# Own-token projections by head pairs: two fp32 column tiles in place of split fp32r products

## The edit

The heads go by pairs. The projections of the own tokens (qk, vz, qr) are no longer split: each is a full fp32 product with 64 stationary columns, one for each of two heads, the first written to output partitions 0 to 63, the second to 64 to 127. A block of them holds both heads' columns. The sample token leaves these products: VectorE multiplies each weight block by the sample's input column and adds over the blocks, and TensorE sums over the partitions by products with a column of ones. The scores and the softmax of a pair stand on 128 rows. The blocks of the next pair are put between the key and value blocks of this one. The ring has seven blocks. Cache rows are copied in five pieces a pair, and keys and values are stored for both heads at once.

```diff
-SLOTS = 5
+SLOTS = 7
...
-KVC_AFTER_QR = ((), (0,), (1,), (2, 3))
-
-
 def block_list():
 
-    out = []
-    for h in range(H):
-        out += [("qk", 4 * h + j) for j in range(4)]
-        out += [(k, h) for k in ("k0", "k1", "v0", "v1")]
-        if h % 2 == 0:
-            out += [("vz", 2 * h + j) for j in range(4)]
-    for i in range(4):
-        out += [("qr", 4 * i + j) for j in range(4)]
-        out += [("kvc", b) for b in KVC_AFTER_QR[i]]
+    out = [("qk", i) for i in range(8)]
+    for p in range(PAIRS):
+        a, b = 2 * p, 2 * p + 1
+        later = [("qk", 8 * p + 8 + i) for i in range(8)] if p < PAIRS - 1 else [("qr", i) for i in range(8)]
+        out += [("k0", a), ("k1", a)] + [("vz", 4 * p + i) for i in range(4)]
+        out += [("k0", b), ("k1", b)] + later[0:3]
+        out += [("v0", a), ("v1", a)] + later[3:6]
+        out += [("v0", b)] + later[6:8] + [("v1", b)]
+    out += [("qr", i) for i in range(8, 12)] + [("kvc", 0)] + [("qr", i) for i in range(12, 16)] + [("kvc", b) for b in range(1, 4)]
...
-SPLIT_KINDS = ("qk", "k0", "v0", "vz", "qr", "kvc", "zr", "ga", "gb", "a", "r", "o", "gate")
+SPLIT_KINDS = ("k0", "v0", "kvc", "zr", "ga", "gb", "a", "r", "o", "gate")
 SPLIT = [b for b in BLOCKS if b[0] in SPLIT_KINDS]
 DIRECT = [b for b in BLOCKS if b[0] not in SPLIT_KINDS]
+TILED = [b for b in BLOCKS if b[0] in ("qk", "vz", "qr")]
...
+                if last in tiled_no:
+                    sp.wait_ge(s_fma, tiled_no[last] + 1)
...
+            for s in range(2):
+                mm = pe.matmul(ps[s * OWN:(s + 1) * OWN, 7, TB + 1:TB + 2], rstd0[0:1, A2:T], ones[0:1, 0:1], start=True, stop=True)
+            mm.then_inc(s_col, 1)
+
+        def both_heads(kind, i, bank, n_k, width):
+
+            w = block_in((kind, i)).rearrange("p (k c) -> p k c", k=n_k)
+            per_group = KD // n_k
+            for kk in range(n_k):
+                k = n_k * (i % per_group) + kk
+                for s in range(2):
+                    mm = pe.matmul(ps[s * OWN:(s + 1) * OWN, bank, 0:width], u_near[:, k, OWN:2 * OWN], w[:, kk, s * width:(s + 1) * width],
+                                   start=(k == 0), stop=(k == KD - 1))
+            mm.then_inc(s_wused, 1)
+
+        def wide(kind, i):
+            both_heads(kind, i, 0, 2, CG)
+
+        def vz(i):
+            both_heads("vz", i, 0, 4, 2 * P)
+
+        def sample_columns(acc, bank, n):
+
+            for j in range(n):
+                mm = pe.matmul(ps[:, bank, 400 + j:401 + j], acc[:, j * P:(j + 1) * P], ones[:, 0:1], start=True, stop=True)
+            return mm
+
+        def sample_wide(n):
+            pe.wait_ge(*multiplied(*(("qk", 8 * n + 7) if n < PAIRS else ("qr", 8 * (n - PAIRS) + 7))))
+            sample_columns(acc_q, 1, 8).then_inc(s_scq, 1)
+
+        def sample_vz(p):
+            pe.wait_ge(*multiplied("vz", 4 * p + 3))
+            sample_columns(acc_v, 3, 4).then_inc(s_scv, 1)
...
+        def turn_wide(n):
+            pe.wait_ge(s_c, 16 * 6)
+            pe.wait_ge(s_qkn, n + 1)
+            turn_rows(qk_n, 4, s_tqk)
+
+        def scores(p):
+            pe.wait_ge(s_kev, 2 * p + 2)
+            pe.wait_ge(s_owna, p + 1)
+            if p:
+                pe.wait_ge(s_vn, p)
+                pe.wait_ge(s_oev, p)
+            for s in range(2):
+                pe.matmul(ps[s * OWN:(s + 1) * OWN, 5, 0:T], q_t[:, 0, s * OWN:(s + 1) * OWN], k_t[:, s, 0:T], start=True, stop=True)
+            for s in range(2):
+                pe.matmul(ps[s * OWN:(s + 1) * OWN, 6, 0:NG1], q_t[:, 1, s * OWN:(s + 1) * OWN], k_t[:, s, K1:K1 + NG1], start=True, stop=True)
+            pe.matmul(ps[:, 6, NG1:NG1 + ROWS].rearrange("p (s c) -> p s c", s=2), q_t[:, 2, :], k2_t[:, :, 0:OWN], start=True, stop=True).then_inc(s_sc, 1)
+
+        def probs(p):
+            pe.wait_ge(s_p, p + 1)
+            for b in range(4):
+                pe.transpose(ps[:, 7, b * P:(b + 1) * P], sc[:, b * P:(b + 1) * P], ident[:])
+            for b in range(4, 6):
+                mm = pe.transpose(ps[:, 5, (b - 4) * P:(b - 3) * P], sc[:, b * P:(b + 1) * P], ident[:])
+            mm.then_inc(s_pt, 1)
...
-        for h in range(H):
-            if h:
-                pe.wait_ge(s_owna, h)
-                pe.wait_ge(s_vzn, (h + 1) // 2)
-                pe.wait_ge(s_vzt, h // 2)
-            split_columns(ps[0:NC, 0, :], "qk", 4 * h, 4, own_parts, None if h else mean_squares)
-            if h:
-                scores(h - 1)
-                value_rows(h - 1)
-                pe.wait_ge(s_kev, h)
-            all_columns(("k0", h), 1)
-            near_columns(("k1", h), ps[:, 1, 256:256 + NG1 + 1])
-            if h == 0:
+        for i in range(8):
+            if i % 2 == 0:
+                mean_squares(i // 2)
+            wide("qk", i)
+        for p in range(PAIRS):
+            a, b = 2 * p, 2 * p + 1
+            later = [("qk", 8 * p + 8 + i) for i in range(8)] if p < PAIRS - 1 else [("qr", i) for i in range(8)]
+            if p:
+                pe.wait_ge(s_vev, 2 * p - 1)
+            all_columns(("k0", a), 1)
+            if p == 0:
                 norm_columns()
-                pe.wait_ge(s_c, 16 * 5)
-            pe.wait_ge(s_qkn, h + 1)
-            turn_rows(qk_n, s_tqk)
-            if h:
-                near_value_rows(h - 1)
-                pe.wait_ge(s_vev, h)
-            all_columns(("v0", h), 3)
-            if h % 2:
-                pe.wait_ge(s_owna, h + 1)
-                turn_rows(vz_n, s_tvz)
-            if h:
-                probs(h - 1)
-            near_columns(("v1", h), ps[:, 3, 256:256 + NG1 + 1])
-            if h:
-                values(h - 1)
-            if h % 2 == 0:
-                pe.wait_ge(s_owna, h + 1)
-                split_columns(ps[0:NC, 0, :], "vz", 2 * h, 4, own_parts)
+            else:
+                value_rows(p - 1)
+            near_columns(("k1", a), ps[:, 1, 256:256 + NG1 + 1])
+            sample_wide(p)
+            turn_wide(p)
+            if p:
+                values(p - 1)
+            pe.wait_ge(s_owna, p + 1)
+            for i in range(4):
+                vz(4 * p + i)
+            if p:
+                pe.wait_ge(s_vev, 2 * p)
+            all_columns(("k0", b), 3)
+            pe.wait_ge(s_vzn, p + 1)
+            turn_rows(vz_n, 2, s_tvz)
+            near_columns(("k1", b), ps[:, 3, 256:256 + NG1 + 1])
+            sample_vz(p)
+            pe.wait_ge(s_vzt, p + 1)
+            for blk in later[0:3]:
+                wide(*blk)
+            pe.wait_ge(s_kev, 2 * p + 1)
+            all_columns(("v0", a), 1)
+            scores(p)
+            near_columns(("v1", a), ps[:, 1, 256:256 + NG1 + 1])
+            for blk in later[3:6]:
+                wide(*blk)
+            all_columns(("v0", b), 3)
+            probs(p)
+            for blk in later[6:8]:
+                wide(*blk)
+            near_columns(("v1", b), ps[:, 3, 256:256 + NG1 + 1])
...
-                        mm = pe.matmul(out[:, j * P:(j + 1) * P], w[:, k, a:a + P], qr_t[:, 2 * h + k, :], start=(k == 0), stop=(k == 1))
+                        mm = pe.matmul(out[:, j * P:j * P + NC], w[:, k, a:a + P], qr_t[:, 2 * h + k, 0:NC], start=(k == 0), stop=(k == 1))
...
+        value_rows(PAIRS - 1)
+        turn_wide(PAIRS)
+        sample_wide(PAIRS)
+        values(PAIRS - 1)
+        pe.wait_ge(s_qr, 1)
+        for i in range(8, 12):
+            wide("qr", i)
         head_kv(0)
-        quad(("qr", 2))
-        probs(H - 1)
+        for i in range(12, 16):
+            wide("qr", i)
         head_kv(1)
-        values(H - 1)
-        quad(("qr", 3))
-        turn_ret_q(0)
-        turn_ret_q(1)
+        turn_wide(PAIRS + 1)
+        sample_wide(PAIRS + 1)
...
+        def wide_rows(n):
+            act.wait_ge(*used(*(("qk", 8 * n + 7) if n < PAIRS else ("qr", 8 * (n - PAIRS) + 7))))
+            act.activation(qk_n, ps[:, 0, :], ACT.Copy, scale=rms_rows)
+            act.drain().then_inc(s_qkn, 1)
...
+        def times_sample(kind, i):
+            n_k = 4 if kind == "vz" else 2
+            acc = acc_v if kind == "vz" else acc_q
+            group, j = divmod(i, KD // n_k)
+            if kind == "qr":
+                group += PAIRS
+            w = slot((kind, i)).rearrange("p (k c) -> p k c", k=n_k)
+            dve.wait_ge(*loaded((kind, i)))
+            if j == 0 and group:
+                dve.wait_ge(s_scv if kind == "vz" else s_scq, group)
+            for kk in range(n_k):
+                k = n_k * j + kk
+                u_k = u_near[:, k, NG1:NG1 + 1]
+                if k == 0:
+                    dve.tensor_scalar(acc[:], w[:, kk, :], u_k, None, ALU.mult)
+                else:
+                    dve.scalar_tensor_tensor(out=acc[:], in0=w[:, kk, :], scalar=u_k, in1=acc[:], op0=ALU.mult, op1=ALU.add)
+                if kk < n_k - 1:
+                    dve.drain()
+            dve.drain().then_inc(s_fma, 1)
...
+        for p in range(PAIRS):
```

(131 more changed lines are left out.)

401 lines of the change are left out of this document (170 added, 231 removed).

## The computation

```python
u = rms_norm(h, g_pre)
z = jnp.einsum('bsd,de->bse', u, w_in)                 # w_in: 2048 x 22528
qa, ka, va, za, qr, kr, vr, zr, ga, gb = jnp.split(z, split_points, axis=-1)
for g in range(3):                                     # (window, dilation) = (128,1), (512,4), (2048,16)
    o, l = dilated_band(q_g, k_g, v_g, DILATIONS[g], WINDOWS[g], slopes[g])     # 8 heads of 128
ya = combine_groups(outs, lses) * jax.nn.silu(za)
yr, r_new = retention_chunkwise(qr, kr, vr, ret_state, retention_log_decay())   # 8 heads, 256 x 256
yr = rms(yr) * g_ret * jax.nn.silu(zr)
merged = jax.nn.sigmoid(ga) * (ya @ w_a_out) + jax.nn.sigmoid(gb) * (yr @ w_r_out)
h = h + rms_norm(merged @ w_o, g_post)
h = h + jax.nn.sigmoid(h @ w_ple_gate) * (p @ w_ple_proj)
```

## Where the time went without the edit

| | us |
|---|---|
| median of 3 runs | 1246.18 |
| lowest and highest | 1242.87, 1289.91 |
| span of the profiled execution (slowest core) | 1234.9 |
| PE busy | 1104.6 (89%) |
| PEld busy (weight loads, under PE) | 771.3 (62%) |
| DVE (VectorE) busy | 717.0 (58%) |
| ACT (ScalarE) busy | 564.7 (46%) |
| moved by DMA | 295.96 MB, mean 240 GB/s |

### Profiler output for the unedited kernel

How to read it: one execution, slowest core, us unless ns; L and a number is a source line. 1 busy time by engine, 2 the same in 40 slices (tenths; PEclk the granted TensorE clock), 3 DMA queues, 4 the chain that set the end, 5 groups by cost and what they waited for, 6 DMA issues and landing times.

```text
span 1234.9 us, 18325 instructions; the slowest of 8 cores (1204.8 to 1234.9 us)
## 1 busy us (share of the span) xinstructions
PE 1104.6 (89%) x5850; PEld 771.3 (62%) x5850; DVE 717.0 (58%) x1252; ACT 564.7 (46%) x961; POOL 72.7 (6%) x118
## 2 busy tenths in 40 slices
PE   3889976999589968999999889999999999989886
PEld 1676966597559865966699665445555555455453
DVE  5727432834173517377558864417655554899786
ACT  5527321723162316365410453307655432778775
POOL 3200300002000300020000000000000000100001
PEclk9999997999889988999999979999999999999999
DMA  6999399939994988577557676506667989999983
GB/s 216 297 236 319 103 195 259 304 112 178 257 322 140 185 227 309 177 249 254 192 194 284 226 285 256 195 17 220 215 208 273 346 304 288 327 342 316 334 312 113
DMA packets 41677, 295.96 MB, mean 240 GB/s; under 512 B 5545, under 2 KB 5569, under 8 KB 9181
## 3 DMA queue, kind: packets, MB, share of 16 engines
q1 hardware_dynamic: 36384, 253.78, 62.0%
q0 software_dynamic: 5200, 41.01, 13.3%
HBM read 290.27 MB, written 26.48 MB: 256 GB/s over the span
## 4 chain that ended last, share of the span: by engine, by line
PE 61%; DMA 14%; DVE 13%; ACT 4%; issue 3%; DVEq 2%; another core or an unknown queue 2%; ACTq 1%; POOL 0%; SPq 0%; POOLq 0%
DMA weight_blocks<-w_main 14%; DVE weight_parts L916 10%; PE ps L361 9%; PE ps L362 9%; PE ps L363 9%; PE ps L598 5%; PE ps L492 5%; PE ps L609 4%; PE ps L348 4%; PE ps L347 4%; PE ps L484 3%; ACT weight_parts L705 3%; PE ps L334 2%; PE ps L586 1%
## 5 line engine op out<-in xcount | busy, mean ns | idle before, releaser
L916 DVE TENSOR_TENSOR weight_parts<-weight_blocks,weight_parts 128x512 fp32r<-128x512 f32 x752 | 515.7, 702 | 291.9 <-ACT weight_parts L705 284.8
L705 ACT ACTIVATE weight_parts<-weight_blocks 128x512 fp32r<-128x512 f32 x752 | 464.3, 630 | 435.1 <-DMA weight_blocks<-w_main 163.7
L361 PE MATMUL ps<-weight_parts,stationary_u_yr_h 128*65 128x512 f32 x384 | 157.5, 410 | 22.8 <-DVE weight_parts L916 20.5
L362 PE MATMUL ps<-weight_parts,stationary_u_yr_h 128*65 128x512 f32 x384 | 155.1, 404 | 0.0
L363 PE MATMUL ps<-weight_parts,stationary_u_yr_h 128*65 128x512 f32 x384 | 154.2, 402 | 0.0
L348 PE MATMUL ps<-scaled_input_high,weight_parts 128*128 128x258 f32 x512 | 137.3, 288 | 0.0
L347 PE MATMUL ps<-scaled_input_high,weight_parts 128*128 128x256 f32 x512 | 136.6, 287 | 0.0
L347 PEld LDWEIGHTS ps<-scaled_input_high,weight_parts 128*128 128x128 f32 x512 | 99.9, 195 | 0.0
L348 PEld LDWEIGHTS ps<-scaled_input_high,weight_parts 128*128 128x128 f32 x512 | 99.5, 194 | 0.0
L347 PE MATMUL ps<-scaled_input_low,weight_parts 128*128 128x256 f32 x256 | 75.5, 295 | 25.4 <-DVE weight_parts L916 25.4
L361 PEld LDWEIGHTS ps<-weight_parts,stationary_u_yr_h 128*65 128x65 f32 x384 | 53.5, 139 | 69.8 <-issue 39.2
(11 more groups left out here) (237 smaller groups left out, 1234.0 us busy)
## 6 DMA issues: line engine op xcount, KB each, us to landing
weight_blocks<-w_main SPq DMA_DIRECT2D x234, 1024.0 KB, 7.4
_then_absorbed_then_tail<-x_t SPq DMA_DIRECT2D x4, 1026.0 KB, 8.7
weight_blocks<-w_kvc SPq DMA_DIRECT2D x4, 1024.0 KB, 6.7
es_then_rows_then_states<-x_n POOLq DMA_DIRECT2D x4, 1024.0 KB, 9.3
es_then_rows_then_states<-cache POOLq DMA_DIRECT2D x3, 1024.0 KB, 9.2
new<-cache POOLq DMA_DIRECT2D x3, 1016.0 KB, 43.0
es_then_rows_then_states<-state POOLq DMA_DIRECT2D x1, 2048.0 KB, 8.2
rs_out<-es_then_rows_then_states POOLq DMA_DIRECT2D x4, 512.0 KB, 4.2
```

The source lines that it names most:

```text
L361: pe.matmul(out, stat(1, k), hi, start=(k == 0), stop=False)
L362: pe.matmul(out, stat(0, k), hi, start=False, stop=False)
L705: act.activation(parts[:, 0, p % PARTS, :], slot(b)[:, (p % 4) * CG:(p % 4 + 1) * CG], ACT.Copy).then_inc(s_hi, 1)
L916: dve.tensor_tensor(parts[:, 1, p % PARTS, :], slot(SPLIT[p // 4])[:, (p % 4) * CG:(p % 4 + 1) * CG], parts[:, 0, p % PARTS, :].bitcast(F3 ...
```

## On the chip

Faster: a run takes 4.3% less time than it did.

The kernel after takes 1191.67 us (median of 3 runs, 1186.42 to 1195.61), the one before 1246.18. The ratio is 0.957, with a 95% interval of 0.952 to 0.963: 55 us less, where 166 were forecast and at least 76 by the range. The profiled execution's span went from 1234.9 to 1184.9 us. Medians are of all runs, a ratio is of those in which no die (four cores) ran longer at a lower granted clock than the other, and where nearly every run of a kernel was disturbed in this way no ratio is given.

What follows compares the result with a forecast made beforehand. TensorE was taken to bound the heads and retention queries. Gain: 198 (products) - 22 (sample) - 15 (later key block) + 15 (waits) = 176 us, giving 1070 us; allowing for lost overlap, likeliest 1080, range 1045 to 1170.

Steps and rivals of the forecast that it cites:

- The price of the removed products: Heads and retention queries: the three-part products of own columns cost TensorE 236 and 78 us, together 314 us.
- the two column tiles run at the same time: Own-column products of a head pair overlap: 116 us instead of 231, gain 198 instead of 83; chance 7 in 10.
- The sample's one-column products: Added on TensorE for the sample: 64 products, 128 records of 0.17 us, costing 22 us.
- The later first key block: At the start, the first key block stands behind 8 MB of weights instead of 4, some 15 us later.
- VectorE stayed off the path of the heads: VectorE swaps 256 subtractions for at most 128 products' worth, 180 against 157 us, without holding up the kernel.
- 15 us of waits were to come back: Of the 61 us that TensorE waits for VectorE in the changed part, 15 us were to be regained.
- called TensorE the bound: Heads and retention queries, 190 to 320 us: TensorE busy 54 to 55 of every 65 us, DMA at 162 to 265 GB/s.

## Review

### Why the prediction was wrong

The direction was right; the size was forecast three times too large, and the range missed.

**The price of the removed products was the step that failed.** The prediction took the busy time of three groups, one for each of the three source lines of a split product (79.6 + 78.5 + 78.3 us for the 192 contraction steps of the heads), and added them up; with 1.22 us for each of the 64 steps of the retention queries, got in the same way, that made 314 us. But the records of the three lines lie over one another, and each group's busy time counts the shared moments again. This is the kernel before, from the middle of a head's queries (start and length in us):

```profile
103.23 0.39 PE L361 MATMUL ps<-weight_parts,scaled_input_low 128*65 128x512 f32 x1
103.46 0.40 PE L362 MATMUL ps<-weight_parts,scaled_input_high 128*65 128x512 f32 x1
103.69 0.40 PE L363 MATMUL ps<-weight_parts,scaled_input_high 128*65 128x512 f32 x1
103.93 0.39 PE L361 MATMUL ps<-weight_parts,scaled_input_low 128*65 128x512 f32 x1
```

A record is 0.39 to 0.40 us long, and the next one starts after 0.23 us. A step of three is 103.93 - 103.23 = 0.70 us, in which the first and the last line are the same product of two neighbouring steps; with 0.23 us each it is 0.69, and 256 such steps would cost 177 us. In the whole trace the records of the three lines, no moment counted twice, cover 144.4 us in the heads and 47.2 us in the retention queries, 192 us or 0.75 us a step, since stretches at a lower clock and the full length of the last record before each wait are in them. This is one such stretch of 32 steps (its length is 26.17 us, TensorE is busy for 24.49, which is 0.77 us a step, and the clock is 0.92; two records of neighbours touch its ends):

```profile
216.91:243.08 26.17, 24.49 (x98) 13.84 (x98) 21.34 (x39) 20.14 (x32) 0.00 (x0) 0.92 0.92 295
```

A run that did every one of these 768 products twice took 145 us more than the kernel before beside it (1440.36 against 1295.76), where the price of 314 would have asked for 250 at least, waits deducted. The new products take 95.9 + 35.9 = 132 us, so the exchange saves 192 - 132 = 60 us of TensorE and not the forecast 198. This is the main cause of the miss: 176 us were forecast by the sum, of which 122 (314 - 192) never existed. The Trainium skill, in "Perfetto Trace Analysis", section "Tensor Engine Instruction (MATMUL, LD_WEIGHTS)", says that the end of a matmul in the profile is computed from its size and not observed; by that, length is no price, and the trace agrees (0.39 us long, 0.23 us apart). "TensorE: Matmul & The Clock Gate" in the Trainium skill, section "Wait — 56ns, not 53.3ns?", gives 215.7 ns from start to start for 512 columns; here the median is 230 ns.

**That the two column tiles run at the same time was right.** Twelve 512-column fp32 products took 5.37 us, and 10.61 us once both heads of a pair were sent to one half of the output partitions. Over the whole kernel that is 132 against 229 us of TensorE, the latter at a lower clock (0.91 against 0.94). The Trainium skill, "TensorE: Matmul & The Clock Gate", section "Measured speedup vs the span model", has 2.38 times for three column tiles of 32; these runs show 1.98 times for two of 64 in fp32. 132 us instead of the forecast 116 has two main sources. The first pair's 32 products, which wait for x and weights block by block, took 5.12 + 6.13 + 5.35 + 6.56 = 23 us where 14 is the rate of the others, at a granted clock of 0.80 from 44 to 62 us. And the 32 products of 256 columns of a pair took 8.2 to 9.7 us, 0.26 us each at best, not the 0.225 of the estimate. Two of these lines of the kernel after (start, length, records, two to a product):

```profile
36.07 6.13 PE L401 MATMUL ps<-weight_blocks,hen_ret_scores_then_proj 128*64 128x512 f32 x16 [3.77 <-DVEq L996]
...
89.49 8.49 PE L401 MATMUL ps<-weight_blocks,hen_ret_scores_then_proj 128*64 128x256 f32 x64 [4.88 <-ACTq L804]
```

**The sample's one-column products** were put at 22 us and took 11.1 + 3.8 = 15 us. **The later first key block** was put at 15 us: its products of the high input part began at 49.2 us before and at 65.9 after, 17 us later. VectorE stayed off the path of the heads as forecast: it was busy for 692 us against 717, and no wait of TensorE for a split key or value block of the heads is left.

**15 us of waits were to come back, and none did.** Idle time is 130.3 us before and 135.1 after. The waits for split parts and probabilities went, and 47.7 us of waits for the copied value rows came. In this chain ScalarE copies those rows only after it has split the pair's second key block, and that block lands late. The kernel after around one such wait (TensorE is busy for 0 us from 180 to 190 us; a packet's time is counted where it starts, so that the DMA share of a short window can exceed 1). The columns are window and length, busy us of TensorE, its weight loads, VectorE, ScalarE and GpSimd, then the granted clock, the DMA's share and GB/s:

```profile
170.00:180.00 10.00, 9.93 (x88) 9.69 (x86) 0.00 (x0) 0.00 (x0) 2.51 (x5) 1.00 1.01 208
180.00:190.00 10.00, 0.00 (x0) 0.00 (x0) 0.00 (x0) 0.00 (x0) 0.00 (x0) 0.55 1.25 248
190.00:200.00 10.00, 2.24 (x11) 2.27 (x11) 3.97 (x12) 4.09 (x9) 0.49 (x1) 0.50 0.62 211
200.00:210.00 10.00, 10.00 (x55) 7.02 (x56) 5.87 (x9) 0.00 (x0) 0.00 (x0) 0.58 0.53 165
210.00:220.00 10.00, 10.00 (x87) 8.85 (x83) 6.18 (x9) 0.48 (x1) 0.00 (x0) 1.00 0.84 273
```
```profile
194.06 2.19 ACT L753 ACTIVATE weight_parts<-weight_blocks 128x512 fp32r<-128x512 f32 x4 [33.68 <-DMA weight_blocks<-w_main]
```

The second view is ScalarE's split of that block: it had been waiting 33.68 us for it. With the copies of cache rows left out TensorE's wait for the value rows is 1.2 us instead of 47.7.

**What made the measured gain.** The main cause is the cheaper own products. In the traces of the two kernels TensorE's busy time fell by 55 us (1104.6 to 1049.8) and its idle time rose by 5, at a lower mean clock (0.962 and 0.947 on the first die), so the clock gave nothing. And with no cache row copied in either kernel, the kernel before took 1166.62 us and the one after 1114.68, 52 us less (ratios of 0.937 and 0.900 to the kernel before), and the stage behind the changed part began 51 us earlier; 39 us of it is TensorE's busy time (1084.2 to 1045.2 us). Of the 55 us, the exchange less the sample's sums gives 60 - 15 = 45, and the scores on 128 rows give some 6 (groups of 8.6 + 3.0 + 2.2 us before, 4.3 + 2.0 + 1.6 after). Without the copies the exchange is 186 - 131 = 55 us, the sample and the scores are the same, and two other stages cost some 10 us more in the kernel after (59.4 to 64.8 us for the absorbed products, 13.3 to 17.7 for the products with the probabilities), which brings it to the 39 measured within 3.

The cheaper products are not all of it. With both heads of a pair sent to one half of the output partitions the products took 229 us, more than the 192 they replaced, and the kernel was still at 0.983 of before (0.975 to 0.991). So the tiles side by side are worth 0.026 to 0.037, 33 to 48 us, and something else in the change paid for the dearer products; what, was not tried apart. And the gain reaches the end only while the blocks come in time. The copies alone held the kernel before by 76 us (1242.31 to 1166.62). With the copies issued three at a time as before and not one at a time, the kernel after is at 0.989 of before (0.977 to 1.001), and with five ring slots instead of seven at 1.040 (1.028 to 1.053). So the spread of the copies (40 to 54 us) and the two slots (103 to 117 us) are not extras: without either, the saving of the products is lost, wholly or nearly, and TensorE's longest wait, 47.7 us for the value rows, is 63.5 and 79.6 us. The parts don't add up. The prediction had looked at mean GB/s of the DMA (162 to 265) and called TensorE the bound. In those same windows, 190 to 320 us, the DMA was busy for 0.73 to 0.86, and what it carried beside the weights held TensorE.

What stays open is how much the order of ScalarE's work is worth by itself: with the value rows copied ahead of the split the kernel took 1210.07 us where the kernel before took 1295.76, and the kernel after did not run on that chip.

### What to carry to other kernels

Take the price of a matmul from the distance between starts in the timeline, or from the busy time of an engine in a window that holds all of them; never add the busy times of groups whose records alternate. Two fp32 products of 64 stationary columns in different halves of the output partitions took together as long as one alone, that is 0.45 us each at 512 columns, where three fp32r passes took 0.69: a third less, not two thirds. Before TensorE is made faster, look at the DMA's busy share and not only at its GB/s: this kernel, with a share of 0.81 from 60 to 560 us and side traffic, was held by that traffic for 76 us, and one run without it told so.

### What was not expected of the hardware

Copies from memory to memory were dear in DMA time. The queue that carries them took 13.3% of 16 engines' span with them (164 us) and 4.9% without (57 us), so the 22 MB of cache rows took 107 us of all 16 engines, 206 GB/s, while the weight queue moved 253.78 MB in 62.0% of 1234.9 us, 331 GB/s. They cost the kernel before 76 us although they have no reader in it.

A wait cost more than its length. In the windows from 170 to 220 us above TensorE is idle from 180 to about 198 us, the granted clock falls to 0.55 and then to 0.50, the lower of its two levels (1.2 GHz), and it is 0.58 still from 200 to 210 us, where TensorE is busy all the time. Without the copies the clock from 60 to 560 us rose from 0.93 to 1.00 in the kernel before.
